# Softmax reciprocals applied to the gates by token, not to the attention output by head

## The edit

With `by_token` the first attention stores its reciprocals as it has them, tokens on partitions, and leaves out the turn on TensorE and the copy behind it. The output projection of that attention loads all of them in one DMA of 64 KB (`ti`), between the first gates and the first attention output. Behind each 2·silu(g) it multiplies the gate tile by the reciprocal of the token and head. The multiply of a by spread reciprocals, and the 16 DMAs of 256 KB for it, are gone. The later attention stays as it was.

```diff
-def attend_pairs(nc, name, C, heads, nq, nkeys, scale, sums):
+def attend_pairs(nc, name, C, heads, nq, nkeys, scale, sums, by_token=False):
...
+                if by_token:
+                    return
                 pe.wait_ge(rc_done, 1)
                 pe.wait_ge(o_out, len(units))
                 pe.transpose(O[0:n, 0, 0:P], rc[:, :], C["ident"]).then_inc(r_mm, 1)
...
                 v.reciprocal(rc[:, :], sm[:, :]).then_inc(rc_done, 1)
+                if by_token:
+                    return
...
+                if by_token:
+                    g.wait_ge(rc_done, 1)
+                    g.dma_start(sums, rc[:, :]).then_inc(r_stored, 16)
+                else:
+                    g.wait_ge(r_out, 1)
+                    g.dma_start(sums, rT[:, :]).then_inc(r_stored, 16)
...
+        ti = f.sb("ti", [P, K // 64, n]) if token_sums is not None else None
+        t_in, silu_done = f.sem("t_in"), f.sem("silu_done")
...
                 if g_ is not None:
                     load_g(0)
+                if ti is not None:
+                    sp.dma_start(ti[:, :, :], token_sums).then_inc(t_in, 16)
                 load_a(0)
...
-                    v.scalar_tensor_tensor(out=th[:, i % 2], in0=th[:, i % 2], scalar=1.0, in1=g_[:, i % 2], op0=ALU.add, op1=ALU.mult).then_inc(gs_done, 1)
+                    e = v.scalar_tensor_tensor(out=th[:, i % 2], in0=th[:, i % 2], scalar=1.0, in1=g_[:, i % 2], op0=ALU.add, op1=ALU.mult)
+                    if ti is not None:
+                        e.then_inc(silu_done, 1)
+                        v.wait_ge(silu_done, i + 1)
+                        v.wait_ge(t_in, 16)
+                        x = th[:, i % 2].rearrange("p (h d) -> p h d", d=64)
+                        e = v.tensor_tensor(x, x, ti[:, :, i:i + 1].to_broadcast([P, K // 64, 64]), ALU.mult)
+                    e.then_inc(gs_done, 1)
...
-    out_project_t(nc, "a_out", C, S["aoT"], A["a_out_w"][0], LT, S["h1"][CTX:T, :], S["h2"], gate=S["mod"][0, 1, 2 * D:3 * D], silu_rows=S["ag"], sums=S["a_inv"])
+    out_project_t(nc, "a_out", C, S["aoT"], A["a_out_w"][0], LT, S["h1"][CTX:T, :], S["h2"], gate=S["mod"][0, 1, 2 * D:3 * D], silu_rows=S["ag"],
+                  token_sums=S["a_inv"].rearrange("a (b c) -> (a b) c", c=P).rearrange("p (h q) -> p h q", q=LT))
```

More of the change, by code:

```diff
@@ L1317, in _ @@
                     g.dma_start(heads[2 * x][2], o[:, x % 2]).then_inc(stored[x % 2], 16)
-                g.wait_ge(r_out, 1)
-                g.dma_start(sums, rT[:, :]).then_inc(r_stored, 16)
+                if by_token:
[4 more added lines that the diff above has]
+                    g.dma_start(sums, rT[:, :]).then_inc(r_stored, 16)
                 for b in range(2):
@@ L1322, in _, with out_project_t @@
                 g.wait_ge(r_stored, 16)
-def out_project_t(nc, name, C, aT_dram, w, n, resid, dst, gate=None, silu_rows=None, sums=None):
+def out_project_t(nc, name, C, aT_dram, w, n, resid, dst, gate=None, silu_rows=None, sums=None, token_sums=None):
     K = w.shape[0]
@@ L1566, in attention_layer @@
                   S["aoT"][h // 2 * P:(h // 2 + 1) * P, :]) for h in range(16)]
-        attend_pairs(nc, "a_at", C, heads, LT, T, 64 ** -0.5, S["a_inv"].rearrange("h (q t) -> (h q) t", t=P))
-    out_project_t(nc, "a_out", C, S["aoT"], A["a_out_w"][0], LT, S["h1"][CTX:T, :], S["h2"], gate=S["mod"][0, 1, 2 * D:3 * D], silu_rows=S["ag"], sums=S["a_inv"])
+        attend_pairs(nc, "a_at", C, heads, LT, T, 64 ** -0.5, S["a_inv"].rearrange("h (q t) -> (h q) t", t=P), by_token=True)
+    out_project_t(nc, "a_out", C, S["aoT"], A["a_out_w"][0], LT, S["h1"][CTX:T, :], S["h2"], gate=S["mod"][0, 1, 2 * D:3 * D], silu_rows=S["ag"],
+                  token_sums=S["a_inv"].rearrange("a (b c) -> (a b) c", c=P).rearrange("p (h q) -> p h q", q=LT))
 NG, NHG, HD, NS_, DI = 8, 4, 64, 128, 2 * D
```

## What the kernel has to compute

```python
    p = jax.nn.softmax(s, axis=-1).astype(v.dtype)
    o = jnp.einsum('bgrqk,bkgd->bqgrd', p, v)
...
    ol = lax.map(lambda qb: attend(qb, k_all, v_all), q_blocks)
    ol = jnp.moveaxis(ol, 0, 1).reshape(bsz, L, A_W)
    o_lat = (ol * jax.nn.silu(gl)) @ out_w
```

## Baseline

| What | us |
|---|---|
| median of three runs | 5541.91 |
| the profiled execution, time | 5537.31 |
| the profiled execution, span | 5535.5 |
| a_out, from its first load (2530.91) to the issue of its last store (2695.95) | 165 |
| 2531 to 2580: TensorE busy / VectorE busy, granted clock | 7.45 / 15.19, 0.53 |
| 2580 to 2690: TensorE busy / VectorE busy, granted clock | 94.93 / 51.50, 0.94 |
| the eight multiplies by reciprocals (L1484), busy / idle before them, two waits | 9.8 / 28.4 |

### One profiled run, no edit

One profiled execution on the slowest core, in us unless ns is written; L12 is line 12 of the kernel. 1 busy time (PEld: TensorE's weight loads), 2 busy tenths in 40 slices (PEclk: granted clock), 3 DMA queues, 4 the chain that ended last, 5 costly groups with the idle time before them and its releaser, 6 DMA issues. The chain is left out here.

```text
span 5535.5 us, 67438 instructions
## 1 busy us (share of the span) xinstructions
PE 4291.9 (78%) x26282; PEld 3330.0 (60%) x26282; DVE 2559.6 (46%) x4272; ACT 1601.4 (29%) x3000; POOL 805.5 (15%) x1046
## 2 busy tenths in 40 slices
PE   4799996995969899995588477627977876399994
PEld 1688885774754778884476477513554455366663
DVE  2355555995640466664411578546542231321212
ACT  3122222664120345552311333224432221111110
POOL 2000000110000220000100334222001200222321
PEclk7799998998989999997789788759997988599997
DMA  6222222224541000004322100010033025188895
GB/s 231 55 91 81 86 91 81 98 74 141 167 138 47 32 9 9 13 9 128 128 82 82 55 16 16 32 39 5 9 107 108 32 98 197 47 335 355 338 354 225
DMA packets 387083, 586.93 MB, mean 106 GB/s; under 512 B 102792, under 2 KB 278408, under 8 KB 361040
## 3 DMA queue, kind: packets, MB, share of 16 engines
q1 hardware_dynamic: 323472, 466.45, 24.7%
q0 software_dynamic: 56384, 116.11, 5.8%
q10 hardware_dynamic: 6912, 0.05, 0.1%
HBM read 586.70 MB, written 129.97 MB: 129 GB/s over the span
## 5 line engine op out<-in xcount | busy, mean ns | idle before, releaser
L1759 PE MATMUL mp_acc<-h0T,mp_w 128*128 128x512 f32 (+1 forms) x3456 | 663.6, 355 | 12.5 <-DVE mp_w L1815 12.5
L1759 PEld LDWEIGHTS mp_acc<-h0T,mp_w 128*128 128x128 f32 x3456 | 572.3, 190 | 103.8 <-DVE mp_w L1815 12.9
L1280 DVE TENSOR_REDUCE a_at_mx<-a_at_S 128x1 f32<-128x1280 f32 x128 | 190.9, 1492 | 193.7 <-PE a_at_S L1225 193.7
L414 PE MATMUL n_pt<-constants,n_xn 128*128 128x128 f32 x368 | 82.5, 401 | 194.3 <-DVE n_xn L397 194.2
L637 PE MATMUL m_out_acc<-m_out_w,m_out_a 128*128 128x512 f32 x864 | 204.4, 396 | 19.6 <-DVE m_out_a L699 19.6
L2601 PE MATMUL hg_O<-hg_v,hg_M 128*128 128x128 f32 x1024 | 154.4, 314 | 80.0 <-DVE hg_M L2541 79.9
L1822 DVE SCALAR_TENSOR_TENSOR mp_ca<-mp_u,m_cw,mp_ca 128x1284 f32<-128x1284 f32 x128 | 199.2, 1556 | 4.6
L3090 DVE SCALAR_TENSOR_TENSOR moe_sg<-moe_th,moe_gu 128x256 f32<-128x256 f32 x48 | 20.2, 421 | 388.6 <-ACT moe_th L3056 388.6
L1225 PE MATMUL a_at_S<-a_kT,a_qT 128*128 128x512 f32 (+1 forms) x768 | 181.2, 372 | 21.9 <-ACT a_at_pT L1300 1.9
L637 PEld LDWEIGHTS m_out_acc<-m_out_w,m_out_a 128*128 128x128 f32 x864 | 162.8, 190 | 57.7 <-DVE m_out_a L699 23.9
L414 PEld LDWEIGHTS n_pt<-constants,n_xn 128*128 128x128 f32 x368 | 67.0, 210 | 215.6 <-DVE n_xn L397 213.5
(11 more groups left out here) (566 smaller groups left out, 9236.2 us busy)
## 6 DMA issues: line engine op xcount, KB each, us to landing
mw_gate<-in_moe_w_gate_dram SPq DMA_DIRECT2D x32, 2048.0 KB, 15.1
mw_up<-in_moe_w_up_dram SPq DMA_DIRECT2D x32, 2048.0 KB, 20.1
mw_down<-in_moe_w_down_dram SPq DMA_DIRECT2D x32, 2048.0 KB, 12.5
mp_w<-in_m_in_w_dram SPq DMA_DIRECT2D x48, 512.0 KB, 4.2
scratch_cv<-mp_cv POOLq DMA_DIRECT2D x32, 640.0 KB, 3.2
n_xw<-in_mod_w_dram SPq DMA_DIRECT2D x8, 2048.0 KB, 10.9
scratch_sz<-mp_zo POOLq DMA_DIRECT2D x16, 640.0 KB, 3.7
ms_cx<-scratch_cv SPq DMA_DIRECT2D x8, 1280.0 KB, 6.1
```

Source lines behind the costliest of these rows:

```text
L414: e = pe.transpose(pt[:, i % 2, k], xn[:, i % 2, k * P:(k + 1) * P], C["ident"])
L1280: v.tensor_reduce(mx[:, i:i + 1], S[i % 2][:, :, :].rearrange("p b n -> p (b n)")[:, 0:nkeys], AX.X, ALU.max).then_inc(mx_done, 1)
L1759: mm = pe.matmul(pp[:, i % BANKS, 0:b - a], w[:, c % 2, k], h[:, k, a:b], start=(t == 0 and k == 0), stop=(t == 2 and k == KD - 1))
```

## On the chip

Run time stayed within half a per cent, down by 0.48%.

The changed kernel took 5513.43 us (median of six runs, 5509.47 to 5519.23) against 5540.31 us for the kernel before (six runs, 5532.9 to 5548.28). The ratio is 0.9952, with a 95% interval of 0.9941 to 0.9962, so about 27 us less (21 to 33).

What follows compares the result with a forecast made beforehand. The prediction held that VectorE's waits for spread reciprocals delayed everything at the head of a_out and again at tile 1. Gains of 9 + 8 + 0.5, about 18 us, from 5541.9 gave 5523 us, range 5514 to 5535.

Steps and rivals of the forecast that it cites:

- the two waits of VectorE: Start of a_out: VectorE idles until spread reciprocals land, 15 us after issue, then 8.72 us at tile 1; both removed.
- the head of the projection: Start of a_out to the first weight cast: without the reciprocal wait, the cast comes about 9 us sooner.
- the first weights set the first cast: Head of a_out: weights issued near 2532.5 land 11.5 us later, near 2544, and now set the cast, not the gates.
- fewer bytes in flight: Head of a_out: less DMA traffic perhaps raises the first cast's gain from about 8.5 us to 10.
- The second wait: VectorE's 8.72 us wait at tile 1, before 2579.01: given back less about 1 us, counted as 8.
- The 1 us taken off: Tile 1: about 1 us deducted from the 8.72 us because its gates land close to the last split.
- The end of the attention: End of the attention, without turn and copy: gives about 0.5 us.
- The multiply, taken as an equal exchange: Each a_out tile: the multiply moves behind silu with the same 1024 elements per partition, kept at 1.23 us.
- the rival in which a repeated operand halves the rate: Multiply 2.5 us on eight tiles (+10 us), waits not given back: about 5551 us; chance of any slower result 0.04.
- their rhythm: Later tiles of a_out, which wait for no reciprocals: left at 14.3 us each.
- The sum: Whole kernel: 9 + 8 + 0.5, about 18 us less than 5541.9.

## Review

### Why the prediction named the right cause and too small a gain

The main cause of the measured gain is that the 16 loads which spread the reciprocals over 64 partitions each are gone. Put back into the changed kernel and waited for, with nothing else undone, they brought the time from 5513 back to 5539 us, against about 5540 before, and the output projection from 149.9 back to 169.5 us.

The prediction, 5523 us with 5514 to 5535, was right in direction and named the two waits of VectorE that ended. The measured 5513.43 us lies 0.6 us below its range. The step that failed is the term for the head of the projection, put at 9 us where the traces show 11.2. Mis-sized terms are only part of the miss: the traces give 19.9 us in all, which taken from 5541.9 is 5522, inside the range. The rest of the 27 us is a difference between groups of runs that no trace explains. Point by point:

- **The head of the projection, put at 9 us, gave 11.2.** This is the term that was mis-sized. The prediction let the first weights set the first cast and took 11.5 us for their landing. That is the median of four loads in the trace of the kernel before, not a figure of the first ones: the first two, right behind the spread loads in the queue, took 16.6 us there (their median), and so held the very cost that was to go. In the changed kernel these two took 8.9 us (all four 7.2), and ScalarE waited for none of them: the gates' chain led to the first cast, 10.33 us after the first load, and not the weights. With the spread loads put back but read by nobody, ScalarE did wait for the weights, 9.16 us, and the cast came at 19.75 us. The prediction's "fewer bytes in flight" was there, but as an allowance of 1 to 2 us.
- **The second wait, put at 8 us, gave 9.4.** This is the wait of VectorE for the reciprocals of the second tile of tokens, tile 1. Its 8.72 us came back whole. The 1 us taken off, because the gates of tile 1 would land late, was not due: ScalarE began their tanh at 2555.52 and VectorE its silu at 2556.99, directly behind the last weight split, which began at 2554.78 and takes 2.29. The last split also came 0.6 us sooner after the first cast than before.
- **The end of the attention, put at 0.5 us, gave 0.13.** With this part alone the kernel took 5535.98 us beside 5536.43. The store of the reciprocals is issued 1.24 us after the reciprocal began instead of 1.95, but the projection's first load hardly moves with it (5.41 us behind the start of the reciprocal instead of 5.54); what else releases that load was not tried.
- **The multiply, taken as an equal exchange, is one.** The new one takes 1.225 us for the same 1024 elements, so the rival in which a repeated operand halves the rate (about 5551 us) did not come. The later tiles kept their rhythm: seven of them took 100.1 us before, and 101.6 and 100.0 in two traces of the changed kernel. The 101.6 holds one slow group of matmuls more than the others, about 1.6 us, which covers the 0.8 us lost behind tile 1.
- **The sum.** 11.2 + 9.4 + 0.1, less 0.8 lost behind tile 1, is 19.9 us in the profiles where the prediction had 18. The medians show 27 us (21 to 33) in the first group of runs and 21.7 (14 to 29) in a second. In the second the changed kernel repeated (5514.7 us, its projection 149.3 us) and the kernel before was 4 us lower. The excess over 20 us is thus no work that the traces show. The two profiled executions took 5537.31 and 5516.4 us, 20.9 apart, one below and one above the median of its group. Single executions also differ ahead of the projection: over eight profiled ones its first load came between 2528.3 and 2533.2 us. What made the kernel before slower in the first group was not found.

How the 19.8 us of the phase divide is shown by adding back one thing at a time. The traffic of the spread loads alone costs 8.3 us (phase 158.2 us, kernel 5524.3). VectorE's wait for them adds 11.3 us (169.5 us, 5539.0). Before these runs I had set two theories against each other, the traffic alone and VectorE's wait alone, and both fell as the sole cause. The stretches of the phase show where each acts, in us:

| | first load to first cast of the weights | to the turn of tile 1's gates | to the next phase |
|---|---|---|---|
| changed kernel | 10.33 | 19.71 | 119.83 |
| spread loads put back, unread | 19.75 | 18.70 | 119.72 |
| put back and waited for | 21.53 | 29.20 | 118.74 |
| kernel before | 21.55 | 29.10 | 119.01 |

At the head the traffic alone brings 9.4 of the 11.2 us, because the first weights are late whoever waits for the reciprocals; the wait adds only 1.8. At tile 1 the traffic brings nothing, and the whole loss is VectorE's wait.

Most of what these loads cost comes from their source. When the kernel before read 64 distinct rows where it had read one row 64 times, to the same places, with the same waits and multiply, the loads landed in 6.0 instead of 13.2 us and the kernel took 5525.5 us, its projection 156.3: 13.4 us less than before. It stayed 6.4 us above the changed kernel's, with VectorE still idle for these loads, 12.8 and 3.4 us.

The Trainium skill, page "DMA: Bandwidth & Descriptors", section "Queues, rings and completion order", says that each DMA engine consumes the descriptors of a queue in the order of its ring. The traces agree: with the unread loads back in the queue, the gates' loads took 13.1 us to land instead of 4.4 and those of the attention output 12.4 instead of 3.9.

### What to carry to other kernels

A landing time read behind a slow transfer in the same queue holds that transfer's cost. When a change removes the slow one, price what stays by a load ahead of it or in a quiet stretch; here the first gates landed in 3.4 us while the median of all gates was 11.8. Where a small factor is spread over partitions by a DMA that repeats its rows, look for a layout in which it lies along the partitions already, as here by token, and let the engine repeat it in its operand at no extra time. And if that multiply stands between an eviction and TensorE's next input, it is not free: leaving it out altogether gave another 12 us.

### What the runs showed of the hardware that was not expected

- Loads of 256 KB, 512 bytes a packet, landed in 13.2 us (median) when each DRAM row was read 64 times, and in 6.0 us from distinct rows. Why a repeated row is slower was not tried further.
- Transfers of another queue suffer too: the stores of the results, issued by GpSimd, landed in 5.0 us in the changed kernel, in 8.0 with the spread loads put back unread, and in 11.3 before. Standing behind the slow loads in their queue is thus not the only way to be slowed by them.
- The 1.25 us of idle that the multiply puts ahead of each turn may cost clock too. Between the first and the last eviction of the changed kernel, six groups of 24 matmuls stand behind a turn with such an idle of 2.25 us. Three of them took 7.3 to 7.4 us, the other three 5.7 to 5.8, at a mean granted clock of 0.95; the first two:

```profile
2575.20 0.66 PE L1411 MATMUL a_out_pt<-constants,a_out_th 128*128 128x128 f32 x4 [2.25 <-DVE a_out_th L1484]
2575.61 7.32 PE L1429 MATMUL a_out_acc<-a_out_w,a_out_b 128*128 128x512 f32 x24
...
2591.11 0.66 PE L1411 MATMUL a_out_pt<-constants,a_out_th 128*128 128x128 f32 x4 [2.25 <-DVE a_out_th L1484]
2591.52 5.75 PE L1429 MATMUL a_out_acc<-a_out_w,a_out_b 128*128 128x512 f32 x24
```

In a second trace of the changed kernel, and in that of the kernel before, the same idles were followed by a slow group two times in six, at a mean of 0.97. Without the multiply the idles were 1.00 us, no group took over 5.8, and the granted clock was 1.00, the 2.4 GHz level. So an idle of 2.25 us alone does not settle whether a group is slow, and that the idle is what lowers the clock was not tried by itself. The Trainium skill, page "TensorE: Matmul & The Clock Gate", section "What's actually happening", describes a clock that is held down unless the engine has been busy. The lower means in the stretches with the longer idles agree with it.
